# Two layers of an encoder trunk on one core: when the bias rows are loaded, and where four small pieces of work stand

### What does this kernel compute?

```python
def even_mixer(h, w_in, w_f, w_out, table):
    proj = h @ w_in
    ...
    oa = dilated_attention(qa, ka, va, table[:, :A_HEADS]).reshape(B, S, A_WIDTH)
    ob = fourier_mix(ub, w_f)       # Re DFT2 over positions x channels, then a linear map per group
    return jnp.concatenate([oa, ob], axis=-1).astype(h.dtype) @ w_out

def diff_attention(...):            # per head: softmax(q0 k0 + bias) - lam * softmax(q1 k1 + bias)
    ...
    a = p[:, :, 0] - lam * p[:, :, 1]
    return jnp.einsum('bhqk,bkhe->bqhe', a, v)

for i in range(DEPTH):
    h = rmsnorm(x, norm_mix_g[i])
    x = x + (even_mixer(...) if i % 2 == 0 else diff_attention(...))
    x = x + sqrelu_mlp(rmsnorm(x, norm_ffn_g[i]), w_ff1[i], w_ff2[i])
return rmsnorm(x, norm_final_g)
```

### What does the change do?

- SyncE loads units 7 to 11 ahead of the bias rows of heads 4 to 11, where only unit 7 stood ahead of them.
- The matmuls of the bias line come behind k-tile 0 of the opening on TensorE, not behind k-tile 5; ScalarE copies their result behind k-tile 3, not 7.
- The first Fourier matmul (`mix_channels`) goes from the middle of a narrow unit to k-tile 12 of it, just ahead of the softmax transposition (`turn_attn`); the last group's goes to the same neighbour in the output projection.
- ScalarE and VectorE split the first values into high and low parts ahead of a half unit of weights, not behind it.
- At the end of layer 2's attention VectorE makes the last head's low part ahead of a half unit of weights.
- Layer 2's first values (banks `ps_aux`, `ps_v`) start with no wait for the bank of the first tokens and with a wait for only the first of the last two sums for the second; before, both sums had to be done at the start.

```diff
             load_bias(sp, bias_first, 0, 0, BIAS_FIRST)
-            load(7)
+            for u in range(7, OPEN + 2 * RAW_SLOTS):
+                load(u)
             load_bias(sp, bias_rest, BIAS_FIRST, BIAS_FIRST, A_HEADS)
-            with sp.Fori(1, UNITS // RAW_SLOTS - 1) as i:
+            with sp.Fori(2, UNITS // RAW_SLOTS - 1) as i:
...
                 open_hi_part(k)
-                if k == 7:
+                if k == 3:
                     act.wait_ge(line_ready, 1)
...
-                    narrow(u + 1, w + 1, first=[values_hi(0, 0, 0)])
+                    narrow(u + 1, w + 1, before=[values_hi(0, 0, 0)])
...
-                    narrow(u + 1, w + 1, to_k, first=[values_lo(0, 0, 0)])
+                    narrow(u + 1, w + 1, to_k, before=[values_lo(0, 0, 0)])
...
-                       (dict(first=[scores1(1, end), combine(end)]), dict(first=[lo_attn(HEADS - 1)]),
+                       (dict(first=[scores1(1, end), combine(end)]), dict(before=[lo_attn(HEADS - 1)]),
...
-                if kt == 5:
+                if kt == 0:
                     bias_rows()
...
-                    narrow(u, w, hooks=({8: [mix_channels(g - 1)]}, {4: [turn_attn(h - 1)], 8: [mix_positions(g - 1)]}))
+                    narrow(u, w, hooks=({}, {4: [mix_channels(g - 1), turn_attn(h - 1)], 8: [mix_positions(g - 1)]}))
...
-                       MID_ATT0, (dict(middle=[mix_channels(GROUPS - 1)], late=[turn_attn(A_HEADS - 1)],
-                                       after=[mix_positions(GROUPS - 1)]),
+                       MID_ATT0, (dict(late=[mix_channels(GROUPS - 1), turn_attn(A_HEADS - 1)], after=[mix_positions(GROUPS - 1)]),
...
-            pe.wait_ge(x_done, QT * G_OUT1 - 1)
-
-            def second_rows():
-                pe.wait_ge(x_done, QT * G_OUT1)
-
-            quarter(U_QKV1, 0, gx, v_banks[1], v_first_done, free=(second_rows, second_rows),
+
+            def own_bank():
+                pass
+
+            quarter(U_QKV1, 0, gx, v_banks[1], v_first_done, free=(own_bank, added(QT * G_OUT1 - 1)),
```

### What did one profiled run look like?

How to read it: one execution, slowest core, us unless ns; L and a number is a source line. 1 busy time by engine, 2 the same in 40 slices (tenths; PEclk the granted TensorE clock), 3 DMA queues, 4 the chain that set the end, 5 groups by cost and what they waited for, 6 DMA issues and landing times.

```text
span 2178.6 us, 30915 instructions
## 1 busy us (share of the span) xinstructions
PE 2158.3 (99%) x11180; PEld 1841.2 (85%) x11180; DVE 1388.0 (64%) x1934; ACT 1022.7 (47%) x1442; POOL 16.9 (1%) x30
## 2 busy tenths in 40 slices
PE   9999999999999999999999999999999999999997
PEld 7888888888888888888888888888888888888886
DVE  6777656755764665675567777657646656755754
ACT  6444445443543443454444544455434434434543
POOL 1000000000000000000000000000000000000000
PEclk9999999999999999999999999999999999999999
DMA  9444346555555555555554444545555555555552
GB/s 377 176 166 172 136 176 229 182 195 193 184 193 193 193 193 193 184 185 191 183 184 162 174 167 174 191 176 193 193 193 182 191 192 187 193 193 193 188 197 98
DMA packets 63268, 409.19 MB, mean 188 GB/s; under 512 B 6836, under 2 KB 12212, under 8 KB 15182
## 3 DMA queue, kind: packets, MB, share of 16 engines
q1 hardware_dynamic: 59614, 402.46, 51.4%
q10 hardware_dynamic: 2944, 3.44, 0.5%
q0 software_dynamic: 624, 2.11, 0.3%
HBM read 405.84 MB, written 2.14 MB: 187 GB/s over the span
## 4 chain that ended last, share of the span: by engine, by line
PE 63%; issue 33%; DMA 1%; DVE 1%; ACT 1%; SPq 0%; POOL 0%; ACTq 0%; DVEq 0%; POOLq 0%
PE acc L1043 20%; PE acc L1047 10%; PE ps_scores L1075 4%; PE ps_scores L1076 4%; PE ps_scores L1077 4%; PE ps_v L1075 3%; PE ps_v L1076 3%; PE ps_v L1077 3%; PE acc L1075 1%; PE acc L1077 1%; PE acc L1076 1%; PE ps_aux L1075 1%; PE ps_aux L1076 1%; PE ps_aux L1077 1%; PE ps_o L1134 1%
## 5 line engine op out<-in xcount | busy, mean ns | idle before, releaser
L657 DVE TENSOR_TENSOR w_lo<-raw,w_hi 128x1024 fp32r<-128x1024 f32 x744 | 908.7, 1224 | 522.7 <-ACT w_hi L359 519.8
L359 ACT ACTIVATE w_hi<-raw 128x1024 fp32r<-128x1024 f32 x744 | 787.1, 1058 | 639.4 <-PE ps_scores L1077 251.8
L1043 PE MATMUL acc<-gx,w_hi 128*128 128x512 f32 x3008 | 947.5, 396 | 0.0
L1047 PEld LDWEIGHTS acc<-gx,w_lo 128*128 128x128 f32 x3008 | 565.0, 188 | 133.2
L1047 PE MATMUL acc<-gx,w_lo 128*128 128x256 f32 x3008 | 591.3, 278 | 0.0
L1043 PEld LDWEIGHTS acc<-gx,w_hi 128*128 128x128 f32 x3008 | 460.4, 189 | 2.2
L1075 PE MATMUL ps_scores<-w_hi,mid 128*128 128x512 f32 x640 | 249.5, 390 | 0.0
L1077 PE MATMUL ps_scores<-w_hi,mid 128*128 128x512 f32 x640 | 249.0, 389 | 0.0
L1076 PE MATMUL ps_scores<-w_lo,mid 128*128 128x512 f32 x640 | 249.0, 389 | 0.0
L366 ACT ACTIVATE copied<-acc 128x256 f32<-128x256 f32 x188 | 72.0, 383 | 319.6 <-PE acc L1047 319.6
L690 DVE TENSOR_TENSOR summed<-acc,copied 128x256 f32<-128x256 f32 x188 | 79.8, 424 | 181.4 <-ACT copied L366 179.9
(11 more groups left out here) (172 smaller groups left out, 1613.8 us busy)
## 6 DMA issues: line engine op xcount, KB each, us to landing
raw<-weights_dram SPq DMA_DIRECT2D x372, 1024.0 KB, 4.8
raw<-opening_dram SPq DMA_DIRECT2D x7, 512.0 KB, 9.2
x<-x_tok_dram SPq DMA_DIRECT2D x2, 1024.0 KB, 13.1
bias<-bias_line SPq DMA_DIRECT2D x2, 1024.0 KB, 13.6
bias<-bias_line ACTq DMA_DIRECT2D x2, 1024.0 KB, 8.8
bias<-x_fm_dram SPq DMA_DIRECT2D x7, 256.0 KB, 9.3
bias<-bias_line SPq DMA_DIRECT2D x2, 512.0 KB, 7.5
bias<-final_gain_dram POOLq DMA_DIRECT2D x1, 1024.0 KB, 7.4
```

Of the source, the lines that this page charges most:

```text
L359: act.activation(w_hi[:, n % RING, :], raw[:, u % RAW_SLOTS, part * HALF:(part + 1) * HALF], ACT.Copy).then_inc(hi_ready, 1)
L657: dve.tensor_tensor(w_lo[:, n % RING, :], raw[:, u % RAW_SLOTS, part * HALF:(part + 1) * HALF], w_hi[:, n % RING, :].bitcast(F32), ALU.sub ...
L1043: pe.matmul(acc[w % 2][:], w_hi[:, n % RING, j * P:(j + 1) * P], gx[:, kt, :], start=kt == 0, stop=False)
L1047: ins = pe.matmul(acc[w % 2][:, SEQ:], w_lo[:, n % RING, i * P:(i + 1) * P], gx[:, kts[i], 0:SEQ], start=False, stop=kts[i] == KT - 1)
```

### What were the times without the change?

| | |
|---|---|
| median of 3 runs | 2180.75 us (2180.3 to 2181.35) |
| profiled execution | 2180.37 us, span 2178.6 us |
| granted TensorE clock, mean | 0.998 |
| TensorE busy | 2158.3 us (99%) |
| VectorE busy | 1388.0 us (64%) |
| ScalarE busy | 1022.7 us (47%) |
| HBM traffic over the span | 187 GB/s |
| TensorE busy, 2100 to 2178 us | 66.65 of 78.00 us |

### What happened to the run time?

The edit hardly moved the run time (-0.34%).

The changed kernel takes 2172.47 us (median of 7 runs, 2172.38 to 2175.91) against 2180.75 us before: 8.3 us less, a ratio of 0.9966 with a 95% interval of 0.9957 to 0.9975. The forecast, 2175.4 us with a range from 2173.8, had the direction and was too small. Of the seven, four lie between 2172.38 and 2172.47 us; the two longest, 2174.16 and 2175.91 us, had a mean granted clock of 0.997 and 0.996 against 0.998. The profiled execution took 2172.99 us (span 2171.2); its second input chunk landed late, which is likely one reason why it lies 0.5 us above the median.

The account below looks back on a forecast made before the run. TensorE was taken to bound the kernel, so only its single waits could go: 2.1 + 1.0 + 0.6 + 0.5 + 1.2 = 5.4 us. Predicted 2175.4 us, range 2173.8 to 2178.2.

Parts of the forecast that it names:

- four Fourier matmuls: Fourier channel matmul's four TensorE waits for scaled channels, 2.0 us, go; fewer switches between kinds may give 0.2; taken 2.1 us.
- layer 2's first value bank: Layer 2's first value bank (ps_aux) isn't the bank of the last sum, so its wait goes: 1.0 us.
- last head's low part: The last head's low part is made ahead of a weight split: 0.6 us.
- opening: Two bias matmuls, about 1.05 us, move behind k-tile 0 where TensorE stands still; about half hides: 0.5 us.
- first values and first transposition: Layer 1: 1.1 us wait at first softmax goes, 0.7 us for first values mostly returns at scores; 1.2 us for both.
- That TensorE bounds the kernel and only its single waits can be gained: Whole kernel: TensorE is busy 2158.3 of 2178.6 us, idle about 20 us, more than 11 at the very end.
- pricing a wait at its listed idle: TensorE's waits were taken at the profile's idle: 2.0 us for four Fourier waits, 1.0 for layer 2's first value bank.
- That the Fourier matmul would be ready four k-tiles later, and its copy still in time: Scaled channels are ready some 1.4 us later; the mixed bank's copy keeps a turn and four k-tiles before the position matmul.
- That the wait for the first values would mostly return at the scores: Scores half a unit later wait for k_t on the same VectorE queue, so most of the 0.7 us returns there.
- That the order of the bias rows acts on TensorE only by the first softmax: ScalarE's 4.0 us weight wait behind 2 MB of bias delays first softmax and channel-map copies; TensorE's 1.1 us wait goes.
- The way to a slower kernel: Bias rows behind unit 11 hold up unit 12 and followers; TensorE runs dry some 8 us: 2183.5 us; chance of slower 0.04.

### Why the forecast had the direction and missed the size

The kernel gained 8.3 us (2180.75 to 2172.47 us), because eight waits of TensorE in the two attention layers went away (four of them at the Fourier matmuls), all but 0.3 us of the last. They were listed as 5.4 us of idle and were worth 7.2 us from start to start. 5.4 us were forecast in all. Between the two profiled executions TensorE's instructions at the end start 7.46 us earlier. The rest lies between profiles and medians: the profiled execution before took 0.4 us less than its median, the one after 0.5 us more.

| part | forecast, us | traces, us |
|---|---|---|
| four Fourier matmuls | 2.1 | 3.13 |
| layer 2's first value bank | 1.0 | 1.31 |
| last head's low part | 0.6 | 0.49 |
| opening | 0.5 | 0.23 |
| first values and first transposition | 1.2 | 2.30 |
| sum | 5.4 | 7.46 |

**That TensorE bounds the kernel and only its single waits can be gained: right.** VectorE's and ScalarE's busy time hardly moved (1388.0 to 1388.1 and 1022.7 to 1022.2 us), and TensorE's list of waits shrank to two entries at the start.

**The step that failed most: pricing a wait at its listed idle.** The forecast took 2.1 us for the four Fourier matmuls (2.0 of idle, 0.2 for neighbours, rounded down) and 1.0 us for layer 2's first value bank. They gave 3.13 and 1.31 us in the traces, and with the Fourier matmuls alone put back the kernel took 2175.61 us, 3.1 us more than the changed one, while the profile again listed 2.0 us of idle. In an unbroken stream the matmuls start every 0.23 us, but each is recorded as 0.39 us long. Idle is counted from the recorded end, so 0.16 us of each stall are not listed. In layer 2 the first 512-column matmul behind the wait is followed after 0.31 us, not 0.23: another 0.08 us. Layer 2's wait: 1.04 + 0.16 + 0.08 = 1.28 us, measured 1.31. First Fourier wait: from 203.97 plus 0.23 to 204.85 us are 0.65 us, listed as 0.48. The four Fourier stalls make 2.6 us by this count; the other 0.5 of the 3.13 lies in changes between kinds of matmul, for which the forecast had 0.2. The Trainium skill ("TensorE: Matmul & The Clock Gate", Step-by-step: what each phase is for) says that in back-to-back matmuls the drain of one is hidden under the fill of the next and that an isolated one can't hide it; by that rule a stall costs more than the gap between records, and the trace agrees with its 0.39 us of record against 0.23 us of step. The Trainium skill ("Perfetto Trace Analysis", Tensor Engine Instruction (MATMUL, LD_WEIGHTS)) adds that a matmul's end is estimated by the profiler; the trace agrees in so far as these ends overlap the next starts.

**That the Fourier matmul would be ready four k-tiles later, and its copy still in time: right.** No wait appeared at either. With the matmul two k-tiles from the transposition and not beside it the kernel took 2172.64 us, 0.2 us more: the later place carries nearly all of the gain, not the neighbour.

**That the wait for the first values would mostly return at the scores, since these had "already waited 0.2 us for k_t" on the same queue of VectorE: wrong.** It didn't return at all. The listed 0.2 us was a total for one line over the whole span, and it was read as a wait of the first scores. It is the wait of one weight load far behind, in layer 2 (TensorE's weight loads before):

```profile
1342.95 0.78 PEld L1134 LDWEIGHTS ps_scores<-k_t,q_t 128*128 128x128 f32 x6 [0.16 <-DVE k_t L704]
```

At the first scores the trace before shows k_t's low part done at 46.99 us (start 46.56, 0.43 us long) and the scores starting at 48.40. In the changed kernel TensorE starts the scores at 47.16 us, behind a k_t that is done at 46.71. The wait for the first values gave 0.97 us and the transposition 1.33: 2.30 where the forecast had 1.2.

**That the order of the bias rows acts on TensorE only by the first softmax: right in mechanism, mis-sized.** Its wait was put near the listed 1.1 us. But what TensorE waited for there stands at a fixed distance behind the landing of weight unit 8: the first transposition starts 7.09 us behind ScalarE's split of that unit, in the kernel before (50.20 and 57.29 us) and with the bias rows alone moved back (50.62 and 57.71 us). So what is won ahead of it is lost there again as long as the order is the old one: with the order alone undone TensorE waits 3.33 us there, with line, values and order undone 1.16 us, and these two profiled runs took 2175.81 and 2175.63 us. With the order alone undone the kernel took 2177.64 us, 5.2 us more than the changed kernel; with the split of the first values alone undone 2174.57 us, 2.1 more, with a like pin to unit 7 (TensorE starts 3.79 us behind its split); with the bias line alone undone 2172.88 us, 0.4 more; with all three undone only 2175.61 us, 3.1 more. The order of loads is the part that lets the others count.

The forecast also had no term for the clock. With only the order undone the two runs at a mean granted clock of 0.998 took 2175.46 and 2175.81 us, 3.0 to 3.3 us more than the changed kernel; the eight at 0.997 took 2176.95 to 2179.05. So the pin accounts for about 3.3 us of the 5.2, and the other 2 go with a lower clock. A fall of the clock behind a stall was traced where the split of the first values alone was undone: behind a stall of 2.25 us the granted clock was 0.54 for 3.7 us (1.00 ahead of it), and nine matmuls took 3.72 us that took 2.16 in the kernel before. Open: where the clock fell in the eight runs, and whether unit 8 also landed later in them.

**The opening, put at 0.5 us for hiding half of the bias matmuls in the wait for k-tile 1: about right.** 0.23 us in the two traces, 0.4 us by the kernel with only this undone (2172.88 us). In the profiled run after, ScalarE waited 1.78 us for the second input chunk (0.96 before), which ate part of it.

**The last head's low part ahead of a weight split, put at 0.6 us: 0.49 us,** since 0.28 us of the wait stayed, which the list of waits doesn't show.

**The way to a slower kernel, that units from 12 on would run late behind the bias rows: didn't happen.** In the changed kernel TensorE has no wait at all behind the opening, but for the 0.28 us named above.

### What carries over to other kernels?

Price a stall of TensorE from start to start of its neighbours, less the ordinary step, and not by the listed idle: here it was 0.2 to 0.3 us more for each. Look behind a long stall too: the stall can be followed by matmuls at half the clock, as in one trace here that lost 1.6 us so. Where a wait hangs on a transfer that lands when it lands, ask what the waits ahead of it are worth without it: their gain is lost at the pin, so such parts must be changed together, and undoing them one at a time tells the pin from the rest.

### What did the runs show that was not expected?

- Runs of one kernel can differ by 3.5 us: with only the order of the bias rows undone ten lie between 2175.46 and 2179.05 us, and the changed kernel itself between 2172.38 and 2175.91 in seven. In both the longest runs have the lower mean granted clock (0.997 or 0.996 against 0.998). Where the changed kernel lost it was not traced.
- Coming early to a pinned wait can make a kernel slower: with the order, the line and the first values undone it took 2175.61 us, with the order alone undone 2177.64. That the lower clock behind the longer stall does it fits the means of the granted clock, but was not traced.
- Beside each other the small float32 matmuls and transpositions save little: three groups of them moved apart cost 0.2 us in all.
